# Packed first loads, gathered halo sums and held-back v panels in a gMLP and FFN layer

## The edit

- `x`, and the two halves of panels 0 and 1, are stored in memory so that each load reads one contiguous block; the gains of the two norms of x become an array of their own.
- For panels 0 and 1 TensorE goes over the three chunks once for each of the three products (`v_first`), and waits for low parts only ahead of the products that need them.
- SyncE issues v panel p (4 to 15), and its x tile, only when TensorE has used panel p - 4 (`AHEAD`).
- The halo's two columns leave `mix`: `halo_sums` forms them with the four columns of `ws_halo` as the stationary side and 512 columns of v moving, for each of the four groups, `halo_turn` transposes them, and VectorE finishes them in `halo_drain`. A `mix` is then four matmuls in one PSUM bank instead of six in two, four banks in turn, four panels behind instead of three; GpSimd's product with u is in two pieces.
- One warm-up matmul less; the output projection waits for the u of its own bank only.

```diff
     OUT_ORDER = [(2 * pair + i, half) for pair in range(KT // 2) for half in range(2) for i in range(2)]
     RAW, SPLIT = 4, 4
     HALVED = 2
-    WARM_UP = 11
+    AHEAD = 3
+    WARM_UP = 10
     SUM_AFTER = 5
-    MIX_LAG = 3
+    MIX_LAG = 4
+    BLOCK = 32
     LATE_MIX = 2
     EARLY = 12
     LAST_PANELS = 2
...
-        mixed = sb("mixed", [P, MIX_RING, 2 * BOTH])
+        mixed = sb("mixed", [P, MIX_RING, WIDE])
-        ws_split = sb("ws_split", [P, 2, GROUPS, 2 * BOTH], f32r)
-        par = sb("par", [P, params.shape[1]])
+        ws_own = sb("ws_own", [P, CH - 1, GROUPS, 2, P], f32r)
+        ws_halo = sb("ws_halo", [P, GROUPS, 2, HALO], f32r)
+        halo_rows = sb("halo_rows", [P, COLS])
+        halo_mixed = sb("halo_mixed", [P, AT, HALO])
+        par = sb("par", [P, 2 * KT + params.shape[1]])
...
             return U_BANKS[i % len(U_BANKS)]
 
         def mix_bank(i):
-            return MIX_BANKS[2 * (i % 2)]
+            return MIX_BANKS[(i + 1) % len(MIX_BANKS)]
 
         def z_bank(j):
             return Z_BANKS[j % len(Z_BANKS)]
...
         H_STEPS = {8: (0,), 9: (1,), 10: (2, 3), 11: (4,), 12: (5,), 13: (6,), 14: (7,)}
         WS_PARTS = ((OWN, P, 0), (0, P, HALO), (0, P, HALO + P))
 
+        def ws_part(c, s):
+            return ws_own[:, c - 1, :, s, :] if c else ws_halo[:, :, s, :]
+
         X2_WINDOWS = (0, P, WIDE - P)
         X2_PARTS = ((0, P, 0), (0, P, P), (OWN, P, 2 * P))
 
         @block.sync
         def _(sp):
             def load_x(k):
-                sp.dma_start(x[:, k, :], x_t[:, k, :]).then_inc(x_loaded[k], 16)
+                sp.dma_start(x[:, k, :], x_t[k]).then_inc(x_loaded[k], 16)
 
 
             for p in range(PANELS):
+                if AHEAD < p < U0:
+                    sp.wait_ge(w_used, p - AHEAD)
                 if p < KT:
                     load_x(p)
                 if p < HALVED:
-                    sp.dma_start(w_raw[:, p, 0:COLS], weights[p, :, 0:COLS]).then_inc(first_loaded[p], 16)
-                    sp.dma_start(w_raw[:, p, COLS:PANEL], weights[p, :, COLS:PANEL]).then_inc(w_loaded[p], 16)
+                    halves = weights[p].rearrange("q n -> (q n)").rearrange("(h q n) -> h q n", h=2, q=P)
+                    sp.dma_start(w_raw[:, p, 0:COLS], halves[0]).then_inc(first_loaded[p], 16)
+                    sp.dma_start(w_raw[:, p, COLS:PANEL], halves[1]).then_inc(w_loaded[p], 16)
                     continue
                 if p >= RAW:
                     sp.wait_ge(w_ready, p - RAW + 1)
                 sp.dma_start(w_raw[:, p % RAW, :], weights[p]).then_inc(w_loaded[p % RAW], 16)
 
                 if p == RAW - 1:
-                    sp.dma_start(par[:, 2 * KT:], params[:, 2 * KT:]).then_inc(par_loaded, 16)
+                    sp.dma_start(par[:, 2 * KT:], params).then_inc(par_loaded, 16)
                 if p == 2 * RAW:
                     sp.dma_start(b_v[:, :], v_bias.partition_broadcast(P)).then_inc(b_v_loaded, 16)
                 if p == 2 * RAW + 1:
...
                         act.wait_ge(par_loaded, 16)
                         act.wait_ge(v_ready, CH * (GROUPS - 1))
                     if i >= U_RING:
-                        act.wait_ge(gate_done, i - U_RING + 1)
+                        act.wait_ge(gate_done, 2 * (i - U_RING + 1))
                     nc.scalar.activation(u[:, i % U_RING, :], ps[:, u_bank(i), 0:WIDE], ACT.Gelu_apprx_tanh,
                                          bias=b_u[:, i:i + 1]).then_inc(u_gelu, 1)
+                    if i == MIX_LAG - 1:
+                        act.wait_ge(rows_cleared, 1)
+                        for g in range(0, GROUPS, 2):
+                            act.wait_ge(halo_summed, g + 1)
+                            nc.scalar.activation(halo_rows[g * BLOCK:g * BLOCK + 2 * HALO, :],
+                                                 ps[0:2 * HALO, MIX_BANKS[g], :], ACT.Copy).then_inc(halo_taken[g], 1)
                 for k in H_STEPS.get(p, ()):
                     h_hi(operand_b, k, g_mix, k)
 
...
             def mix_drain(i):
 
                 g = i // (AT // GROUPS)
-                bank = mix_bank(i)
-                sums = ps[:, bank:bank + 2, :]
-                into = mixed[:, i % MIX_RING, :].rearrange("p (h n) -> p h n", h=2)
-                bias = b_s[:, g * 2 * BOTH:(g + 1) * 2 * BOTH].rearrange("p (h n) -> p h n", h=2)
+                sums = ps[:, mix_bank(i), :].rearrange("p (c s n) -> p c s n", c=CH - 1, s=2)
+                into = mixed[:, i % MIX_RING, HALO:WIDE].rearrange("p (c n) -> p c n", c=CH - 1)
                 dve.wait_ge(mix_done, i + 1)
                 if i >= MIX_RING:
                     dve.wait_ge(gated_ready, i - MIX_RING + 1)
-                nc.vector.scalar_tensor_tensor(out=into, in0=sums[:, :, 0:BOTH], scalar=g_v[:, i:i + 1], in1=bias,
+                nc.vector.scalar_tensor_tensor(out=into, in0=sums[:, :, 0, :], scalar=g_v[:, i:i + 1], in1=b_own[:, g],
                                                op0=ALU.mult, op1=ALU.add).then_inc(mix_half, 1)
                 dve.wait_ge(mix_half, i + 1)
-                nc.vector.scalar_tensor_tensor(out=into, in0=sums[:, :, BOTH:2 * BOTH], scalar=g_v[:, i:i + 1], in1=into,
+                nc.vector.scalar_tensor_tensor(out=into, in0=sums[:, :, 1, :], scalar=g_v[:, i:i + 1], in1=into,
                                                op0=ALU.mult, op1=ALU.add).then_inc(mix_drained, 1)
+
+            def halo_drain():
+
+                per = AT // GROUPS
+                turned = ps[:, MIX_BANKS[0], :].rearrange("p (t g r) -> p g t r", t=per, g=GROUPS)
+                into = halo_mixed[:, :, :].rearrange("p (g t) r -> p g t r", g=GROUPS)
+                gain = g_v.rearrange("p (g t) -> p g t", g=GROUPS).unsqueeze(3).to_broadcast([P, GROUPS, per, HALO])
+                bias = b_halo.unsqueeze(2).to_broadcast([P, GROUPS, per, HALO])
+                dve.wait_ge(halo_turned, 1)
+                nc.vector.tensor_copy(into, turned[:, :, :, 0:HALO]).then_inc(halo_step, 1)
+                dve.wait_ge(halo_step, 1)
+                nc.vector.tensor_tensor(into, into, turned[:, :, :, HALO:2 * HALO], ALU.add).then_inc(halo_step, 1)
+                dve.wait_ge(halo_step, 2)
+                nc.vector.tensor_tensor(into, into, gain, ALU.mult).then_inc(halo_step, 1)
+                dve.wait_ge(halo_step, 3)
+                nc.vector.tensor_tensor(into, into, bias, ALU.add).then_inc(halo_step, 1)
 
             def gated_lo(i):
                 dve.wait_ge(gated_hi_ready, i + 1)
-                nc.vector.tensor_tensor(gated[:, 1, i, :], mixed[:, i % MIX_RING, 0:WIDE], gated[:, 0, i, :].bitcast(f32),
+                nc.vector.tensor_tensor(gated[:, 1, i, :], mixed[:, i % MIX_RING, :], gated[:, 0, i, :].bitcast(f32),
                                         ALU.subtract).then_inc(gated_ready, 1)
 
             def add_residual(m):
...
                     v_lo(GROUPS - 1, 2)
                 if p == U0 + 1:
                     dve.wait_ge(root_ready, 2)
-                    for c, (t0, t1, col) in enumerate(WS_PARTS):
+                    for c in range(CH):
                         dve.wait_ge(ws_hi_ready, c + 1)
                         nc.vector.scalar_tensor_tensor(
-                            out=ws_split[:, 1, :, col:col + t1 - t0], in0=ws[:, :, t0:t1], scalar=r_v[:, c:c + 1],
-                            in1=ws_split[:, 0, :, col:col + t1 - t0].bitcast(f32), op0=ALU.mult,
-                            op1=ALU.subtract).then_inc(ws_ready, 1)
+                            out=ws_part(c, 1), in0=ws[:, :, OWN if c == 0 else 0:P], scalar=r_v[:, c:c + 1],
+                            in1=ws_part(c, 0).bitcast(f32), op0=ALU.mult, op1=ALU.subtract).then_inc(ws_ready, 1)
                     dve.wait_ge(b_s_loaded, 16)
                     dve.wait_ge(par_loaded, 16)
+                if p == U0 + MIX_LAG:
+                    dve.wait_ge(rows_cleared, 1)
+                    for g in range(1, GROUPS, 2):
+                        dve.wait_ge(halo_summed, g + 1)
+                        nc.vector.tensor_copy(halo_rows[g * BLOCK:g * BLOCK + 2 * HALO, :],
+                                              ps[0:2 * HALO, MIX_BANKS[g], :]).then_inc(halo_taken[g], 1)
+                if p == U0 + MIX_LAG + 1:
+                    halo_drain()
                 if U0 + MIX_LAG + 1 <= p < O0:
                     i = p - U0 - MIX_LAG - 1
                     mix_drain(i)
...
             for i in range(AT):
                 pool.wait_ge(mix_drained, i + 1)
                 pool.wait_ge(u_gelu, i + 1)
-                nc.gpsimd.tensor_tensor(mixed[:, i % MIX_RING, 0:WIDE], mixed[:, i % MIX_RING, 0:WIDE], u[:, i % U_RING, :],
+                if i == 0:
+                    pool.wait_ge(halo_step, 4)
+                nc.gpsimd.tensor_tensor(mixed[:, i % MIX_RING, 0:HALO], halo_mixed[:, i, :], u[:, i % U_RING, 0:HALO],
                                         ALU.mult).then_inc(gate_done, 1)
```

(126 more changed lines are left out.)

## The computation

```python
def mixer_gmlp(h, w_in, b_in, v_norm_g, w_s, b_s, w_out):
    z = jax.nn.gelu(h @ w_in + b_in)                  # 1024 -> 4096
    u, v = jnp.split(z, 2, axis=-1)
    v = rms_norm(v, v_norm_g)
    v = v.reshape(bsz, s // 128, 128, 4, 512)         # chunks of 128 tokens, 4 groups
    ws = jnp.where(tril, w_s, 0)                      # 4 x 128 x 128
    v = jnp.einsum('gts,bcsgd->bctgd', ws, v) + b_s.T[:, :, None]
    return (u * v.reshape(bsz, s, 2048)) @ w_out
...
x = x + mixer_gmlp(rms_norm(x, a_norm_g), ...)
h = rms_norm(x, ffn_norm_g)
z = causal_dwconv(h @ w_up, conv_w) + conv_b          # 3 taps, 1024 -> 5632
g, v = jnp.split(z, 2, axis=-1)
x = x + (jax.nn.silu(g) * v) @ w_down
return rms_norm(x, final_norm_g)
```

## Where the time went without the edit

| | |
|---|---|
| median of 3 executions (range) | 379.1 us (378.25 to 394.79) |
| the profiled execution, time and span | 377.58 us, 375.9 us |
| spans of the 8 cores | 375.0 to 375.9 us |
| TensorE busy | 367.5 us, 98% |
| VectorE, ScalarE, GpSimd busy | 265.7, 215.1, 37.5 us |
| chain that ended last | TensorE 95%, DMA 2%, issue 1% |
| bytes moved | 65.29 MB, 174 GB/s |
| granted TensorE clock, mean of a core | 0.996 to 0.999 |

### Its profile

One profiled execution on the slowest core, in us unless ns is written; L12 is line 12 of the kernel. 1 busy time (PEld: TensorE's weight loads), 2 busy tenths in 40 slices (PEclk: granted clock), 3 DMA queues, 4 the chain that ended last, 5 costly groups with the idle time before them and its releaser, 6 DMA issues.

```text
span 375.9 us, 6385 instructions; the slowest of 8 cores (375.0 to 375.9 us)
## 1 busy us (share of the span) xinstructions
PE 367.5 (98%) x2526; PEld 342.4 (91%) x2526; DVE 265.7 (71%) x403; ACT 215.1 (57%) x348; POOL 37.5 (10%) x52
## 2 busy tenths in 40 slices
PE   7999999999999999999999999999999999999994
PEld 6788888899999999999999999999999998888882
DVE  2694469689676687555799999988888887455321
ACT  4862795786544544535476668666566655434413
POOL 0002103210221230101231000000000000000001
PEclk9999999999999999999999999999999999999999
DMA  7999333346667424655454556555555554454302
GB/s 163 336 311 259 149 112 112 112 169 195 189 145 201 143 83 168 207 188 188 155 184 147 169 174 214 203 195 189 195 177 175 183 197 175 168 202 174 129 0 112
DMA packets 19326, 65.29 MB, mean 174 GB/s; under 512 B 2272, under 2 KB 3424, under 8 KB 19168
## 3 DMA queue, kind: packets, MB, share of 16 engines
q1 hardware_dynamic: 19152, 64.87, 52.2%
q10 hardware_dynamic: 144, 0.01, 0.0%
HBM read 63.82 MB, written 1.05 MB: 173 GB/s over the span
## 4 chain that ended last, share of the span: by engine, by line
PE 95%; DMA 2%; issue 1%; DVE 0%; ACT 0%; SPq 0%; POOLq 0%; POOL 0%; ACTq 0%
PE ps L745 91%; DMA w_raw<-weights 2%; PE ps L793 2%; PE ps L794 1%; PE ps L920 0%; PE ps L769 0%; PE ps L775 0%; DVE scratch L691 0%; DVE w_lo L557 0%; ACT w_hi L345 0%; POOLq L69 0%; POOL r_out L698 0%; ACT scratch L388 0%; SPq L269 0%; SPq L262 0%
## 5 line engine op out<-in xcount | busy, mean ns | idle before, releaser
L447 DVE TENSOR_TENSOR w_lo<-w_raw,w_hi 128x1024 fp32r<-128x1024 f32 x112 | 139.1, 1243 | 71.1 <-ACT w_hi L301 70.4
L301 ACT ACTIVATE w_hi<-w_raw 128x1024 fp32r<-128x1024 f32 x112 | 118.0, 1055 | 98.6 <-PE ps L745 97.1
L745 PE MATMUL ps<-operand_a,w_hi 128*128 128x258 f32 x768 | 138.5, 282 | 0.2 <-ACT scratch L388 0.2
L745 PEld LDWEIGHTS ps<-operand_a,w_hi 128*128 128x128 f32 x768 | 119.0, 189 | 0.4 <-ACT scratch L388 0.4
L745 PE MATMUL ps<-operand_a,w_lo 128*128 128x258 f32 x384 | 108.8, 283 | 0.0
L745 PE MATMUL ps<-operand_b,w_hi 128*128 128x258 f32 x448 | 82.3, 285 | 0.0
L745 PEld LDWEIGHTS ps<-operand_a,w_lo 128*128 128x128 f32 x384 | 72.5, 189 | 0.0
L745 PEld LDWEIGHTS ps<-operand_b,w_hi 128*128 128x128 f32 x448 | 69.3, 189 | 0.1
L745 PE MATMUL ps<-operand_b,w_lo 128*128 128x258 f32 x224 | 63.2, 282 | 0.0
L745 PE MATMUL ps<-w_hi,operand_a 128*128 128x512 f32 x186 | 59.1, 396 | 1.3 <-DVE w_lo L557 1.3
L745 PE MATMUL ps<-w_hi,operand_c 128*128 128x512 f32 x176 | 55.7, 395 | 0.0
(11 more groups left out here) (88 smaller groups left out, 295.7 us busy)
## 6 DMA issues: line engine op xcount, KB each, us to landing
w_raw<-weights SPq DMA_DIRECT2D x112, 512.0 KB, 4.4
x<-x_t SPq DMA_DIRECT2D x8, 192.0 KB, 7.7
w_raw<-weights SPq DMA_DIRECT2D x4, 256.0 KB, 7.0
row<-v_bias SPq DMA_DIRECT2D x1, 1024.0 KB, 9.1
out<-scratch SPq DMA_DIRECT2D x4, 256.0 KB, 2.5
b_s<-gate_bias SPq DMA_DIRECT2D x1, 520.0 KB, 12.1
row<-out_gain SPq DMA_DIRECT2D x1, 512.0 KB, 8.2
ws<-gate_w SPq DMA_DIRECT2D x1, 256.0 KB, 8.9
```

The lines of the kernel that those rows point to most:

```text
L301: nc.scalar.activation(w_hi[:, p % SPLIT, :], w_raw[:, p % RAW, :], ACT.Copy).then_inc(w_hi_ready, 1)
L447: nc.vector.tensor_tensor(w_lo[:, p % SPLIT, :], w_raw[:, p % RAW, :], w_hi[:, p % SPLIT, :].bitcast(f32), ALU.subtract).then_inc(w_ready, 1)
L745: mm = nc.tensor.matmul(out_ap, left[l], right[r], start=first and n == 0, stop=last and n == 2)
```

## Forecast, written ahead of the run

TensorE was taken to bound the kernel. 379.1 us, less 1.2 (start), plus 2.8 (stall), less 2.2 (mixes), plus 2.3 (halo matmuls and transposes), gave 380.8 us, range 377.5 to 384.0.

## Measured

Change in run time: +5.0%.

The changed kernel took 396.58 us (median of 6, 394.74 to 397.31) against 377.92 us for the kernel before; the ratio is 1.0505, 95% interval [1.0486, 1.0525]. On another chip all four executions of the same kernel kept it: 386.34 us beside 378.60 us, ratio 1.0200 [1.0167, 1.0232].

What follows compares the result with a forecast made beforehand.

Steps and rivals of the forecast that it cites:

- no change beyond 2%: Whole kernel: the case that the time stays within 2% of the kernel before, chance 0.91; slower had 0.06, faster 0.03.
- TensorE bounds the kernel: Whole kernel: TensorE is busy 98% of the span, so only work taken from its stream or idle time added counts.
- packing and reordering the first panels: Start: low part of panel 0's second half goes last, packed halves may land sooner; 1.2 us saved of 1.34 us idle.
- the late issue of panel 9: First norm: panel 9, issued at panel 5's use, lands 4.4 us later; `diag` ends about 40.5, TensorE waits some 2.8 us.
- I count one such stall: Held-back loads: only panel 9's stall of 2.8 us enters the sum, since later v panels have slack.
- The slack that the prediction gave to the v panels: v panels after panel 9: about two panels of slack, so no further stall is counted.
- the mixes save 2.2 us: Sixteen mixes: each loses two tiny matmuls, 0.14 us together, 2.2 us saved in all.
- the halo sums cost 2.3: Halo on TensorE: eight added matmuls of 512 columns cost 1.7 us, four transposes 0.6 us; cancels the mixes' saving.
- the transposes: Halo sums: four added transposes on TensorE, estimated at 0.6 us.
- The slower way named in the prediction: Panel 9 queues behind the 1 MB bias load: stall about 7.2 us, then some 3 us at the norm's row copy; 388.2 us.

## Review

### Why the prediction was wrong

The main cause that the runs show, for some 8 of the 18.7 us by which the first measurement was slower, is the hold-back of the v panels and x tiles: put alone into the kernel before, it took 386.96 us against 378.32, ratio 1.0228 [1.0208, 1.0247]; the whole change with the hold-back alone taken out ran at 0.9964 [0.9948, 0.998]. The whole change took 386.34 us, ratio 1.0200, where all cores kept their clock, already above the 384.0 us at which the forecast range ended. The first measurement, 396.58 us, has some 10 us more, in pairs of cores granted 0.81 of the clock from about 10 to 172 us, for which the prediction had no term. What brings these pairs stays open. The whole change had them in all six executions on one chip, where the kernel before took as long (394.79 us) in one of six, and in none of four on another chip. On a third they came in 12 of 22 executions with a changed or filled start and in none of 18 with the start of before, four of which held the loads back: in these counts they go with the start and do not need the hold-back.

The prediction was 380.8 us, no change beyond 2%, with a range up to 384.0. Its steps:

- That TensorE bounds the kernel, and only what moves its stream counts, held: the loss is in its waits and its clock.
- That packing and reordering the first panels saves 1.2 us did not hold. TensorE's first long pause shrank from 1.34 to 0.43 us on the profiled cores, but a new pause of 0.48 us came at panel 2, whose split began no sooner (13.12 us, against 12.75 before, both behind the DMA). With the hold-back taken out of the change, the first u matmul began 0.3 us earlier on average than in the kernel before, on the six cores that kept their clock (from no earlier to 0.95 us): most of what the first panel gains is waited for again at the third.
- That the late issue of panel 9 delays the norm's `diag`, by way of VectorE's in-order split, held in its mechanism: the wait was 3.3 us on the slowest core, 1.9 to 4.6 by core, against the 2.8 forecast. The landing was taken from the median, 4.4 us; behind a panel and a 1 MB row issued just before, it was 6.4 us to the split.
- "I count one such stall" is the step that failed. The x tiles are held back too, which the sum left out, and every stage behind the split order runs late. On the slowest core of the whole change TensorE waited 1.0 us for the sum of squares, 3.3 for `diag`, 1.1 for the first u operands and 1.6 for the halo rows, of which 0.3 to 0.9 by core remained without the hold-back. A clock granted at 0.57 from 42 to 46 us, for which the sum had no term, adds 1.5 us by count of matmuls. Together that is 7.6 to 8.2 us, where 2.8 stood in the sum; the core's span of 383.8 us was some 9 us above the 374.1 to 374.9 us of cores at full clock without the hold-back, on another chip, so about 1 us is not accounted for. Holding back only panels 4 to 7 and their x tiles already gave 384.5 us, ratio 1.0166 [1.015, 1.0183]. The slack that the prediction gave to the v panels after panel 9 did hold: none of them made TensorE wait on any core of the profiled execution.
- That the mixes save 2.2 us and the halo sums cost 2.3 was off on one side. A mix in a run of the change without the hold-back holds TensorE for 0.40 us where the six matmuls of before took 0.64: 0.24 us times 16 is 3.8 us. The prediction counted only the 0.14 us from the first of the two tiny matmuls to the next wide one; that wide one now takes 0.11 us to the start of its successor, where it took 0.20 behind them. The halo sums cost 1.84 us; the transposes, put at 0.6 us without a row, 0.39; together 2.2 us, about as forecast. The 1.4 us that the rest of the change gains are mostly here.
- The slower way named in the prediction had panel 9 land in twice the time and a second wait, at the copy of the norm's row, 388.2 us. That this is near the 386.34 us measured is luck: on the slowest core the landing was half as long again, not double, and the further waits were others.

The low clock behind a wait shows in the rows: the granted clock of 0.50 in some of them is TensorE's lower level, 1.2 GHz. The Trainium skill, in "TensorE: Matmul & The Clock Gate", Part 1 on the HAM clock gate, says that the array's clock is let through at half rate unless recent activity releases it. The trace of the slowest core agrees: 1.00 before the 3.3 us wait, 0.57 on average over the 4 us behind it, 1.00 after; another core kept 1.00 through a wait as long (last section).

### What to carry to other kernels

A load that is held back must be costed through every in-order engine behind it: here a panel's split stood ahead of the mean, the `diag` and the row copy of a norm on VectorE, so a load needed only three panels later delayed TensorE within one. Take the landing time of the very load in its company (6.4 us behind 1.5 MB), not the median of 112 (4.5 us). And where one core's wait varies, as with these loads, compare the slowest core and the mean core: the hold-back alone cost 7.3 us on the mean and 8.4 on the slowest.

### What was unexpected of the hardware

A wait of TensorE costs more than its length on some cores and not on others, and its length alone does not tell which. In the profiled execution of the first measurement core 5 waited 3.40 us for `diag` and stayed at 1.00, ending at 379.1 us, while core 0 waited 3.3 us and ran at 0.50 from 40 to 46 us, ending at 383.2 us. With the hold-back on panels 4 to 7 alone, core 1 waited 2.29 us for the sum of squares and ran at 0.50 from 36 to 42 us; with the hold-back and needless matmuls ahead of `diag`, core 4 did so over the same stretch behind a wait of 1.9 us, and the other seven cores kept their clock.
